# Keeping one large tile through the mixer, loading the mixer's opening rows in the experts' block, and moving sums between two residuals

## The edit

One tile of 64 KB for each partition, `space`, stays allocated through the mixer, and the mixer's tiles `outs`, `taps`, `x` and `early` become parts of it. The loads of the eight row tiles and of `w_zba` move from the mixer's stream on SyncE to the end of the experts' stream on SyncE, behind waits for the last products (`b_done`) and for the last scatters; GpSimd no longer waits for the last scatters. ScalarE takes one square root of a small tile at the end of the experts. In `joining`, six of the eight sums of a second chunk stand between the two halves of the residual, and the other two behind the second half; before, four stood behind the second half and four behind `scale_rows`.

```diff
--- before.py
+++ after.py
@@ -1577,11 +1577,10 @@
                     take(t - 2)
                 if t >= 1:
                     residual(t - 1, 0)
+                    weigh("second", t, range(KD - 2))
                     residual(t - 1, 1)
-                weigh("second", t, range(KD // 2))
-                if t >= 1:
+                    weigh("second", t, range(KD - 2, KD))
                     scale_rows(t - 1)
-                weigh("second", t, range(KD // 2, KD))
             early, late = slice(0, EARLY), slice(EARLY, NT)
             dve.wait_ge(iota, 6)
             route(early)
@@ -1675,7 +1674,7 @@
     act_s, act_t = (dsa[:, 7 * D + n * F:7 * D + (n + 1) * F] for n in range(2))
     actT = dsa[:, 7 * D + 2 * F:7 * D + 3 * F].rearrange("p (k n) -> p k n", n=P)
     y = [dsa[:, b * D:(b + 1) * D] for b in range(2)]
-    then.gate = sb("gate", [P, D])
+    then.gate, root_table = sb("gate", [P, D]), sb("root_table", [P, 1])
     x_ps = duo[3][:, :, :].rearrange("p a (k n) -> p (a k) n", n=P)
     a_ps, b_ps = (duo[0][:, n, :] for n in range(2))
     t_ps = duo[2][:, 1, :].rearrange("p (k n) -> p k n", n=P)
@@ -1718,6 +1717,15 @@
         down = expert_of(bass.ds(turns * 2 + 1, 1))
         sp.wait_ge(y_done, turns * 2 + 1)
         load_down(down, 1)
+        nx, w_zba = opening_rows(space)
+        w_v = g.d["w_in_2"][0].rearrange("(k p) n -> p k n", p=P)
+        sp.wait_ge(b_done, turns * 2 + 2)
+        sp.dma_start(w_zba[:, :, 0:256], w_v[:, :, C_Z:C_Z + 256]).then_inc(g.zba_loaded, 16)
+        sp.dma_start(w_zba[:, :, 256:ZB], w_v[:, :, C_B:C_B + 2 * H]).then_inc(g.zba_loaded, 16)
+        for b in range(2):
+            sp.wait_ge(scattered[b], turns * 16 + 16)
+        for t in range(NT):
+            sp.dma_start(nx[t], rows(g.d["x2"])[:, t, :]).then_inc(g.n_loaded[t], 16)
 
     def gpsimd(pool):
         n_pairs = pairs(pool)
@@ -1747,7 +1755,6 @@
                                         compute_op=ALU.add).then_inc(scattered[b], 16)
         for b in range(2):
             pool.wait_ge(gathered[b], n_pairs * 16 + 16 * (2 - b))
-            pool.wait_ge(scattered[b], n_pairs * 16)
 
     def tensor(pe):
         turns = pairs_but_one(pe)
@@ -1835,6 +1842,7 @@
                 copy_x(i * 2 + (b + 2), 1 - b)
                 act.wait_ge(a_flipped, i * 2 + (b + 1))
                 nc.scalar.copy(actT[:, :, :], t_ps[:, :, :]).then_inc(a_ready, 1)
+        nc.scalar.activation(root_table[:, :], g.eps[:, :], ACT.Sqrt)
 
     def vector(dve):
         n_pairs = pairs(dve)
@@ -1903,7 +1911,15 @@
 SCAN_AT, SCAN_STEP = 36.0 + 72.5, 3.0
 
 
-def mixer(nc, g):
+ZB = 256 + 2 * H
+
+
+def opening_rows(space):
+
+    return [space[:, t * D:(t + 1) * D] for t in range(NT)], space[:, 12 * D:12 * D + KD * ZB].rearrange("p (k n) -> p k n", n=ZB)
+
+
+def mixer(nc, g, space):
 
 
     WC = 3 * W
@@ -1920,15 +1936,14 @@
         w_qkv = [chunks[:, c, :].rearrange("p (k n) -> p k n", n=CH) for c in range(3)]
         w_half = [chunks[:, 2, b * 2048:(b + 1) * 2048].rearrange("p (k n) -> p k n", n=2 * P) for b in range(2)]
         qT, kT = (chunks[:, c, :].rearrange("p (h s) -> p h s", s=S) for c in range(2))
-        outs = sb("outs", [P, 4 * CH])
+        outs = space[:, 10 * D:12 * D]
         out = [outs[:, b * CH:(b + 1) * CH] for b in range(4)]
 
-        taps = sb("taps", [P, CONV, WC])
-        x_all = sb("x", [P, 2, CONV * CH])
+        taps = space[:, 0:6 * D].rearrange("p (a b) -> p a b", b=WC)
+        x_all = space[:, 6 * D:10 * D].rearrange("p (a b) -> p a b", b=CONV * CH)
         x = [x_all[:, b, :].rearrange("p (j n) -> p j n", n=CH) for b in range(2)]
-        early_x = taps[:, :, :].rearrange("p a b -> p (a b)")
         TAPPED = CONV * WC // D
-        nx = [early_x[:, t * D:(t + 1) * D] if t < TAPPED else x_all[:, 0, (t - TAPPED) * D:(t - TAPPED + 1) * D] for t in range(NT)]
+        nx, w_zba = opening_rows(space)
         nxn = [x_all[:, 1, b * D:(b + 1) * D] for b in range(2)]
         nstat, ngain = sb("nstat", [P, 2 * NT]), sb("ngain", [P, KD])
         qkv = sb("qkv", [P, WC])
@@ -1942,9 +1957,7 @@
         strict, incl, fold = sb("strict", [P, DH]), sb("incl", [P, DH]), sb("fold", [P, DH])
         heads, pairs = [P, H, DH], [P, H // 2, P]
 
-        early, late = sb("early", [P, 8 * W]), sb("late", [P, 8 * W])
-        ZB = 256 + 2 * H
-        w_zba = early[:, 0:KD * ZB].rearrange("p (k n) -> p k n", n=ZB)
+        early, late = space[:, 12 * D:16 * D], sb("late", [P, 8 * W])
         as_heads = lambda b, n: b[:, n * W:(n + 1) * W].rearrange("p (h d) -> p h d", d=DH)
         dkT, dqT = (early[:, n * W:(n + 1) * W].rearrange("p (h n) -> p h n", n=P) for n in range(2))
         qg, vb, kb, dw, diag, dec = (as_heads(early, n) for n in range(2, 8))
@@ -1973,10 +1986,10 @@
         s_ps, t_ps, o_ps = duo[0:2], [by_pair(bank[b]) for b in (4, 5)], [by_pair(bank[b]) for b in (6, 7)]
 
         sem = lambda n: g.sem("mx_" + n)
-        n_loaded, n_squared, n_scaled, n_flipped, n_gain = [sem(f"n_loaded{t}") for t in range(NT)], sem("n_squared"), sem("n_scaled"), sem("n_flipped"), sem("n_gain")
+        n_loaded, n_squared, n_scaled, n_flipped, n_gain = g.n_loaded, sem("n_squared"), sem("n_scaled"), sem("n_flipped"), sem("n_gain")
         n_low, n_high = sem("n_low"), sem("n_high")
         l_loaded, l_masked, l_picked, l_copied, l_written = sem("l_loaded"), sem("l_masked"), sem("l_picked"), sem("l_copied"), [sem(f"l_written{b}") for b in range(LINES)]
-        w_loaded, half_loaded = [sem(f"w_loaded{c}") for c in range(4)], [sem(f"half_loaded{b}") for b in range(2)]
+        w_loaded, half_loaded = [sem(f"w_loaded{c}") for c in range(3)], [sem(f"half_loaded{b}") for b in range(2)]
         product, copied, stored = sem("product"), sem("copied"), [sem(f"stored{b}") for b in range(4)]
         small, zeroed, padded = sem("small"), sem("zeroed"), sem("padded")
         cleared, kk_even, state_even = sem("cleared"), sem("kk_even"), sem("state_even")
@@ -2070,11 +2083,6 @@
 
         @block.sync
         def _(sp):
-            def norm():
-                for t in range(NT):
-                    yield -20.0 if t < 2 else -18.8 if t < TAPPED else -18.2
-                    sp.dma_start(nx[t], rows(g.d["x2"])[:, t, :]).then_inc(n_loaded[t], 16)
-
             def lines_():
                 yield -18.0
                 sp.dma_start(rel[0:32, :], g.d["rel_bias_2"]).then_inc(l_loaded, 16)
@@ -2085,9 +2093,6 @@
                     sp.dma_start(g.d["skew"][h].rearrange("(p n) -> p n", n=LINE)[:, r * SPAN:(r + 1) * SPAN], line[n % LINES]).then_inc(l_written[n % LINES], 16)
 
             def project():
-                yield -19.0
-                sp.dma_start(w_zba[:, :, 0:256], w_v[:, :, C_Z:C_Z + 256]).then_inc(w_loaded[3], 16)
-                sp.dma_start(w_zba[:, :, 256:ZB], w_v[:, :, C_B:C_B + 2 * H]).then_inc(w_loaded[3], 16)
                 for c in range(3):
                     yield -18.5 + c
                     sp.dma_start(w_qkv[c], w_v[:, :, C_QKV + c * CH:C_QKV + (c + 1) * CH]).then_inc(w_loaded[c], 16)
@@ -2164,7 +2169,7 @@
                 sp.dma_start(spare.rearrange("p (h s) -> p h s", s=S), back[:, 0:TAPS, 0:S]).then_inc(t_loaded, 16)
                 sp.dma_start(x_flat[:, 0:(H - TAPS) * S].rearrange("p (h s) -> p h s", s=S), back[:, TAPS:H, 0:S]).then_inc(t_loaded, 16)
 
-            weave(norm(), lines_(), project(), halves(), stores(), conv(), delta_io(), tables())
+            weave(lines_(), project(), halves(), stores(), conv(), delta_io(), tables())
             sp.wait_ge(product, len(jobs))
             for t in range(NT):
                 for c in range(2):
@@ -2216,7 +2221,7 @@
                     if kind == "z" and c == 0:
                         pe.wait_ge(n_low, t + 1)
                         pe.wait_ge(n_high, t + 1)
-                        pe.wait_ge(w_loaded[3], 32)
+                        pe.wait_ge(g.zba_loaded, 32)
                         for k in range(KD):
                             last = nc.tensor.matmul(ps[:, 0:ZB], hT[:, k, t * P:(t + 1) * P], w_zba[:, k, :], start=k == 0, stop=k == KD - 1)
                         last.then_inc(product, 1)
@@ -3512,15 +3517,18 @@
         g.columns_loaded, g.vector_loaded = [nc.alloc_semaphore(f"columns_loaded{b}") for b in range(2)], nc.alloc_semaphore("vector_loaded")
         g.w1_loaded, g.w3_loaded, g.w2_loaded, g.gathered = ([nc.alloc_semaphore(f"{n}{b}") for b in range(2)]
                                                              for n in ("w1_loaded", "w3_loaded", "w2_loaded", "rows_gathered"))
+        g.n_loaded, g.zba_loaded = [nc.alloc_semaphore(f"row_loaded{t}") for t in range(NT)], nc.alloc_semaphore("zba_loaded")
+        whole = ExitStack()
+        space = whole.enter_context(nc.sbuf_tensor("space", [P, 16 * D], F32))
         with ExitStack() as first:
-            space = first.enter_context(nc.sbuf_tensor("space", [P, 16 * D], F32))
```

(3 more changed lines are left out.)

## What the kernel has to compute

```python
def reference(x, c, ...):
    x = first_block(x, c, ...)        # ends: x + g2 * hierarchical_moe(h, ...)
    return second_block(x, c_2, ...)

def second_block(x, c, w_ada, b_ada, norm_attn_g, w_in, ...):
    c_act = jax.nn.silu(c)
    mod = c_act @ w_ada[l] + b_ada[l]
    sh1, sc1, g1, sh2, sc2, g2 = [m[:, None, :] for m in jnp.split(mod, 6, axis=-1)]
    h = _rmsnorm(x, norm_attn_g[l]) * (1.0 + sc1) + sh1
    proj = h @ w_in[l]
    ...
```

## Baseline

| | before |
|---|---|
| median of 3 runs | 3824.5 us (3819.29 to 3826.07) |
| the profiled execution, its span | 3815.21 us, 3813.3 us |
| TensorE busy over the span | 3635.0 us (95%) |
| joining up to the experts, 955 to 1240 us: TensorE, VectorE busy | 263.88, 171.28 us of 285 |
| experts, 1240 to 1965 us: TensorE busy, DMA | 711.39 us of 725, 317 GB/s |
| between experts and mixer, 1965 to 1990 us: TensorE busy | 5.35 us of 25 |
| mixer up to 2080 us, from 2080 to 2760 us: TensorE busy | 86.00 us of 90, 638.71 us of 680 |
| last scatter issued, GpSimd past its wait for it | 1963.86, 1970.2 us |
| longest drain of GpSimd at the end of a block | 4.88 us |
| barrier ahead of the mixer passed, first row tile asked for | 1976.3, 1976.32 us |
| longest wait of TensorE there | 22.09 us, until 1983.82 us |

### Its profile

How to read it: one execution, slowest core, us unless ns; L and a number is a source line. 1 busy time by engine, 2 the same in 40 slices (tenths; PEclk the granted TensorE clock), 3 DMA queues, 4 the chain that set the end, 5 groups by cost and what they waited for, 6 DMA issues and landing times. The chain is left out here.

```text
span 3813.3 us, 45175 instructions
## 1 busy us (share of the span) xinstructions
PE 3635.0 (95%) x17733; PEld 1911.3 (50%) x17733; DVE 1706.5 (45%) x2962; ACT 930.7 (24%) x1929; POOL 472.9 (12%) x364
## 2 busy tenths in 40 slices
PE   7999999999998999999979999999898999999999
PEld 4544444555444444444435558765654444444444
DVE  3488998655556000000012335465452343344246
ACT  2321112454231222222223213222342211111001
POOL 0032541310000121121110112121000000000000
PEclk8999999999998999999989999999799999999999
DMA  5222232022554899999954222232103111111434
GB/s 177 78 102 102 89 110 96 13 78 69 189 193 149 310 339 331 335 337 330 339 188 163 76 71 87 75 106 78 40 12 138 31 44 44 44 44 44 126 117 160
DMA packets 289574, 520.15 MB, mean 136 GB/s; under 512 B 21740, under 2 KB 100676, under 8 KB 288110
## 3 DMA queue, kind: packets, MB, share of 16 engines
q1 hardware_dynamic: 271838, 467.71, 35.4%
q0 software_dynamic: 12976, 43.54, 4.0%
q10 hardware_dynamic: 4576, 6.33, 0.5%
HBM read 454.03 MB, written 63.50 MB: 136 GB/s over the span
## 5 line engine op out<-in xcount | busy, mean ns | idle before, releaser
L1758 PE MATMUL jn_duo<-space,dsa 128*128 128x512 f32 x1024 | 453.4, 596 | 4.9 <-ACT dsa L1826 4.9
L601 PE MATMUL ch_side<-aT,space 128*128 128x512 f32 x896 | 393.1, 597 | 0.0
L1855 DVE SCALAR_TENSOR_TENSOR dsa<-jn_duo,ex_weight,ex_gate 128x1024 f32<-128x1024 f32 x32 | 41.1, 1284 | 639.8 <-PE jn_duo L1774 639.8
L1758 PEld LDWEIGHTS jn_duo<-space,dsa 128*128 128x128 f32 x1024 | 193.2, 191 | 236.7 <-issue 236.7
L601 PEld LDWEIGHTS ch_side<-aT,space 128*128 128x128 f32 x896 | 168.7, 191 | 213.0 <-issue 211.0
L3063 PE MATMUL en_bank<-en_h,en_up 128*128 128x512 f32 x528 | 233.8, 592 | 0.0
L1774 PE MATMUL jn_duo<-aT,dsa 128*128 128x512 f32 x512 | 227.7, 598 | 0.7 <-ACT dsa L1837 0.7
L727 DVE MAX8 ch_best<-ch_score 128x8 f32<-128x384 f32 (+5 forms) x192 | 171.6, 894 | 6.1
L2232 PE MATMUL mx_duo<-mx_chunks,mx_region 128*128 128x512 f32 x384 | 172.3, 602 | 0.4 <-ACT mx_outs L2502 0.4
L728 DVE MATCH_REPLACE8 ch_score<-ch_best,ch_score 128x384 f32<-128x384 f32 (+5 forms) x192 | 168.1, 875 | 0.0
L3063 PEld LDWEIGHTS en_bank<-en_h,en_up 128*128 128x128 f32 x528 | 100.2, 190 | 125.8 <-issue 125.8
(11 more groups left out here) (537 smaller groups left out, 5629.7 us busy)
## 6 DMA issues: line engine op xcount, KB each, us to landing
space<-exp_w SPq DMA_DIRECT2D x64, 2048.0 KB, 12.8
aT<-exp_w SPq DMA_DIRECT2D x32, 2048.0 KB, 15.0
en_up<-w_down SPq DMA_DIRECT2D x132, 256.0 KB, 3.6
space<-ada_w SPq DMA_DIRECT2D x12, 2048.0 KB, 8.8
space<-w_ada SPq DMA_DIRECT2D x12, 2048.0 KB, 8.0
mx_x<-proj_padded SPq DMA_DIRECT2D x96, 256.0 KB, 3.6
aT<-w_in SPq DMA_DIRECT2D x7, 2048.0 KB, 8.6
en_up<-w_gate SPq DMA_DIRECT2D x22, 512.0 KB, 5.0
```

The source lines that it names most:

```text
L601: last = nc.tensor.matmul(side_ps[i % 2][:, :], hT[:, k, t * P:(t + 1) * P], w[n % 2][:, k, :], start=k == 0, stop=k == KD - 1)
L1758: last = nc.tensor.matmul(ps[:, :], xT[b][:, k, :], w13[b][s][:, k, :], start=k == 0, stop=k == KD - 1)
```

## Timing with the edit

The edit saved 0.58% of the run time.

| | before | after |
|---|---|---|
| median | 3821.89 us (4 runs, 3818.78 to 3826.07) | 3798.58 us (4 runs, 3793.19 to 3801.46) |
| ratio, 95% interval | | 0.9942, 0.9929 to 0.9955 |
| span of the profiled execution | 3813.3 us | 3796.6 us |

The medians stand 23.3 us apart, the two profiled executions 16.7 us. The executions of one kernel differ by up to 17 us: in two later comparisons the kernel before had medians of 3817.82 us (22 runs, 3808.93 to 3826.21) and 3816.57 us (7 runs). Against those the change is worth some 18 to 19 us, an estimate, since the runs of after belong to the first comparison.

What follows compares the result with a forecast made beforehand. Where the change acts, TensorE was taken to set the time, with only its waits to be had. The forecast was 3824.5 - 9.5 (joining) - 6 (mixer opening) = 3809 us, 8 times in 10 between 3802 and 3818.

Steps and rivals of the forecast that it cites:

- The four waits of TensorE in joining: In joining, TensorE's waits of 2.38, 2.31, 2.41 and 2.42 us for merged rows should all go: minus 9.5 us.
- VectorE's wait of 4.57 us for the chunk: In joining, the next chunk would be asked for about 5 us earlier, more than this 4.57 us wait.
- The opening of the mixer: Between experts and mixer, TensorE stands still 22.1 us; ScalarE would start near 1975 instead of 1980.0: minus 6 us.
- the table load: At the mixer's opening, ScalarE's table load of 1.28 us would be done earlier, within the minus 6 us.
- SyncE's eight issues: At the barrier before the mixer, the row issues, about 3.5 us, must be waited for; barrier's end at about 1975.
- GpSimd's 4.9 us drain after the scatter: At the barrier before the mixer, this 4.9 us drain would no longer be waited for.
- The sum, 15.5 us: Whole kernel: minus 9.5 us in joining and minus 6 us at the mixer's opening, both expected to reach the end.
- the base, 3824.5 us: Whole kernel: the time before the change, 3824.5 us, from which both gains were taken to reach 3809 us.
- The range of 3802 to 3818 us: Whole kernel: the time after the change was put between these limits 8 times in 10, around 3809 us.

## Afterwards

### Why the prediction named the right places and was too small

**What the change is worth, and through what.** The main cause is in joining. A 2 MB chunk of the second block's modulation is asked for when the last sum of the chunk before it is done; with six sums moved into the 6.3 us in which VectorE waited between the two residuals, that request leaves 5.5 us earlier, and TensorE no longer stands still for merged rows at four tiles. With this part alone the kernel took 3806.31 us beside 3817.82 (ratio 0.9971, 0.9953 to 0.9989); with the same moved sums and only the request held back to its old moment it took 3818.29 us (ratio 1.0006), with all four waits back. The rest comes from the opening of the mixer, where TensorE waits 16.2 us instead of 22.1.

**The four waits of TensorE in joining, put at minus 9.5 us.** The prediction added up the four waits for merged rows, 2.3 to 2.4 us each, and expected all of them to go. They went; the term was too small. From the flips of the third tile to those of the eighth the loop shrank from 166.8 to 155.0 us, by 11.8 us. The wait is not all that a wait costs: behind the first of the four the granted clock was 0.50, the lower of its two levels (1.2 GHz instead of 2.4), the flips took 1.97 us instead of 1.04 and the projection behind them 7.68 instead of 7.03. That is 1.6 us; 0.7 us more are left over around the four waits. In another execution with the four waits, with the sums put back and the rest of the change kept, three of them were followed by half clock and the loop took 172.4 us. Over all eight profiled executions the loop took 155.0 to 155.3 us in the five without the waits, and 166.8, 167.2 and 172.4 us in the three with them. The prediction counted the waits from their rows and left out the slower lines right behind them, which the same trace showed.

**VectorE's wait of 4.57 us for the chunk.** The prediction expected the next chunk to be asked for about 5 us earlier, more than this wait, and concluded that VectorE's wait and with it those of TensorE would go. This step failed. The request left 5.5 us earlier (1030.16 us instead of 1035.71), but from request to first sum the chunk took 10.7 us instead of 7.9: the DMA engines, busy for nearly all of that stretch (341 GB/s), also moved 1.0 MB of stores of rows in it, against 0.02 MB before. With the request held back to its old moment it took 7.9 us again. So the sums began only 2.8 us earlier, and VectorE, which had come to its wait earlier too, still waited 4.68 us. The merged rows of the four tiles were done 0.13, 1.01, 0.87 and 0.12 us before TensorE turned to them. That all four waits went was right, but two of them by a margin of about 0.1 us, which is luck.

**The opening of the mixer, put at minus 6 us.** The prediction had TensorE wait there for rows that were asked for behind the barrier, and expected them earlier, with the table load out of the way. The size was right: from VectorE's last scaled rows of the experts to the first flips 22.05, 21.86 and 22.2 us in three executions with the old opening, 16.18 and 16.48 us in two with the new one, 5.7 us by the means. One step of the reason was wrong. The prediction had the barrier wait for SyncE's eight issues "but no longer for GpSimd's 4.9 us drain after the scatter". GpSimd's drain lasts until 4.2 us behind the landing of the scatter even when GpSimd does not wait for it and begins to drain 6.0 us ahead of the landing: 10.2 us instead of 4.9. Putting GpSimd's wait back lengthened TensorE's wait by only 1.0 us. SyncE's eight issues and its drain ended at 1958.2 us and the overlooked drain of GpSimd at 1958.3, so that the barrier came where the prediction had put it, some 5 us behind the landing, is luck. The early row loads gain because their issue and their flight pass under that drain: asked for behind the barrier again, with nothing else undone, they cost 3.46 us. The table load was sized rightly: left in its old place it is 1.28 us on ScalarE, and TensorE waits 1.43 us longer. These three, each undone alone, are 3.46, 1.0 and 1.43 us and add up to the 5.9 us by which TensorE's wait fell. On the length of a table load the Trainium skill, "ScalarE activation tables: per-element evaluation and per-set limits", section "What a function is on this engine", says that functions of different sets lie one table load of 1283 ns apart; the trace without the early load agrees, with 1.28 us.

**The sum, 15.5 us, and the base, 3824.5 us.** The prediction took 15.5 us from a base of 3824.5 us. The measured 23.3 us (17 to 27 us by its interval) probably holds more than the change. Without the last products of the experts and the mixer, which are taken up below, the two profiles show about 13 us up to the experts' last products, of which 11.8 are the loop, and 5.7 us at the opening, 18 to 19 us in all. The prediction took the median of its three runs for the kernel's level, though the profiled execution it had was at 3815.21 us; later runs of the same kernel had medians of 3817.82 and 3816.57 us. So 3809 us was too high for two reasons that add up: a base 6.7 us above 3817.82, and a gain taken some 3 us too small, together nearly all of the 10.4 us between 3809 and 3798.58. In the comparison at hand the base was high again (3821.89 us), by 4.1 us; with 18 to 19 us that makes up nearly all of the 23.3. The range of 3802 to 3818 us was no wider than the kernel's own executions scatter and left nothing for the uncertainty of the gain.

**What the change does not account for.** The experts' last products took 9.72 us in the profiled execution of before, at a granted clock of 0.71, and 7.13 us after. With the sums of joining put back, so that the instructions up to there stand in the order of before, they took 7.13 us at a granted clock of 1.00, behind the same wait of 2.07 us. So the order of before does not force the 2.6 us, and they are not counted for the change here. But over all eight profiled executions half clock fell on them in two of the three that had the four waits in joining and in none of the five without; whether the waits make it likelier is not shown. The mixer, from its first flips to its output projection, took 906.3 us after and 900.3 before; over all eight profiled executions 900.3, 905.1 and 906.1 us with the old opening, 899.8, 901.3, 906.0, 906.0 and 906.3 with the new one or a variant of it. Short and long ones come with either opening, so these 6 us are no loss by the change that the runs show; they are why the two profiles are only 16.7 us apart.

**What stays open.** The opening's 5.7 us is shown in the traces, not in time: with the opening changed and the sums put back the kernel measured 0.9996 (0.9986 to 1.0005), at most 5.3 us faster. By the ratios the joining part alone is worth 11 us and the opening alone 1.5, together less than the whole measured, and the intervals are too wide to settle it. The full change stands 7.7 us below the joining part alone, but in another comparison. The 18 to 19 us are an estimate too: the change with GpSimd's wait put back and the change without the early table load, 1.0 and 1.4 us worse at the opening, took 3801.35 and 3806.7 us beside 3816.57, 15.2 and 9.9 us less. Part of the latter is explained: in its profiled execution 7.4 us were lost ahead of the first changed line. In each of the three profiled executions that had the waits in joining, at least one was followed by half clock; how often this happens in others the runs do not tell.

### What to carry to other kernels

Where one buffer is refilled behind its last reader, the moment of that reader's last instruction can be what a stage depends on: move the reader's work into a wait ahead of it and the load is asked for earlier, although the engine does not get a microsecond less to do. See then what else moves over the DMA engines at the earlier time, since that takes back part of the lead. Price a wait of TensorE with the lines behind it, not by its own length alone. Ahead of a barrier, look which engine arrives last and for how long, and put issues and loads under that; and take the level of a kernel from more than three runs before forecasting its time.

### What the runs showed of the hardware

- At the end of the block GpSimd's drain ended 4.2 or 5.1 us behind the landing of its last indirect scatter, in all eight profiled executions: 5.1 us in the four in which GpSimd had waited for the scatter (the drain begun 0.25 us behind the landing, 4.88 us long), and 4.2 us in the four in which it had not (begun 6.0 to 6.3 us ahead of the landing, 10.2 to 10.5 us long). SyncE's drain, in the five executions in which SyncE had waited for the scatter, took 0.007 to 0.122 us.
- A wait of TensorE of 2 to 3 us was followed by half clock in some executions and not in others. The wait of 2.07 us ahead of the experts' last products, with one of 0.67 us behind it, was followed by half clock in two of eight executions, in the profiled one of before among them (9.72 us for the products), and by full clock in six (7.13 us); of the four waits in joining, 2.3 to 2.9 us each, one, one and three were followed by half clock in the three executions that had them. The Trainium skill, "TensorE: Matmul & The Clock Gate", section "What's actually happening", says that the throttled clock is the default and that activity releases it, on a rhythm that does not start with the kernel, so that the point at which the clock changes varies from run to run. These traces agree, with the 7.13 and 9.72 us above for the same sixteen products.
